# A table maker on GpSimd is woven into its chain of weight sums, and SyncE stores its tables

## The chip, the cores and the metric

The kernel runs on one core of a Trainium2 chip. The metric is the device time of one execution in microseconds. Five engines run side by side and meet only at semaphores: TensorE (PE, matmuls), VectorE (DVE), ScalarE (ACT), GpSimd (POOL) and SyncE (SP), which here only issues DMAs. Each of them takes its instructions in order, so an engine that waits for a semaphore holds everything that is written behind the wait.

## The reference, cut to what matters

One sequence of 512 tokens with 1024 features in float32 passes through three blocks. The third, with the state space mixer, needs tables of powers of a unit complex number for each pair of groups; it is in these tables that the change lies.

```python
def reference(...):
    x = first_block(...)     # pooling mixer, then the first feed-forward (up, down)
    return second_block(...) # forgetting attention + feed-forward, state space mixer + feed-forward

for i in range(2):                                   # in second_block
    h = rmsnorm(x, mix_pre_gain[i])
    m = fox_mixer(h, ...) if i == 0 else s5_mixer(h, ...)
    x = x + rmsnorm(m, mix_post_gain[i])
    h = rmsnorm(x, ffn_pre_gain[i])
    x = x + rmsnorm((silu(h @ w_gate) * (h @ w_up)) @ w_down, ffn_post_gain[i])

# fox_mixer: q, k, v, gate = h @ w_in; softmax attention of 16 heads with a forget bias; * sigmoid(gate); @ w_out
# s5_mixer:  u = h @ w_in; x_t = a * x_(t-1) + B u_t with complex a = mag * exp(i * lam_im * dt), per group;
#            y = Re(C x) + d * u; gelu; gated; @ w_out
```

## The kernel before, in words

All large matrices come from HBM in tiles of 512 KB, each called a slot: 128 partitions of 1024 float32 numbers. The slots of the whole program are numbered in one row: the two pooling slots, UP1 (44) and DN1 (22) of the first feed-forward, V (8), QKG (24) and FO (8) of the attention, UP2 (44) and DN2 (22) of the second feed-forward, then those of the state space mixer and of the last feed-forward. A ring of five places (`RING`) holds them. SyncE loads slot n when TensorE is done with slot n - 5 (`ring_free`, on `slot_mm`); ScalarE writes a rounded copy `w_hi` (L843), VectorE the rest `w_lo` (L1313), and TensorE multiplies in three passes (L2196 to L2198). ScalarE and VectorE split slot n + 3 (`LEAD`) while TensorE is at slot n, and they do so in the same instruction row as the work of the stage.

The attention runs one head pair a round, eight rounds in all: `scores`, three QKG slots (queries, keys, gate), and with them the maximum, the exponential, the transposes and the products with the values of the round before. The eight FO slots are the output product.

GpSimd has three jobs in this part of the program, in this order:

- `up_sums`: 56 DMAs from HBM to HBM (L2173, L2175), copies and additions that make sums of weight tiles for the last feed-forward. Each waits for the landing of the one before (`sum_step`). The first 24 also wait for a slot of UP1, one each. The last 32 wait for slots of QKG, FO and UP2.
- `turn_tables(k)` for k = 0 to 15, between the first 24 sums and the last 32: 40 small instructions that write `turn_new` by doubling, and then the store to `turn_dram` (L2090). `turn_new` is one buffer, so table k begins when the store of table k - 1 has landed (`turn_out`). The tables are read back in the state space mixer (`turn_load`), behind a wait of SyncE for all 16 stores.
- `weight_sums`: 32 more such DMAs (L2157, L2160), each behind a slot, from the fourth slot of UP2 on.

During DN1 and DN2 VectorE and ScalarE also make the other tables of the state space mixer (`tables`, L1666, L1669), which SyncE stores behind waits between its weight loads (`tables_at`).

Of the kernel before, what the change touches and what calls it, by code (L numbers as in the profile page):

```python
# [23 lines left out]
KT = D // P  # L24
# [46 lines left out]
S_V = S_DN1 + DNS  # L71
S_QKG = S_V + KT
# [14 lines left out]
UP_SUMS = 8 * len(SUM_CHUNKS)  # L87
# [40 lines left out]
def last_up_tile(j):  # L128
    return j // 2 + FH * (j % 2)
# [16 lines left out]
def build(nc, dram, out):  # L146
    with ExitStack() as ctx:
# [11 lines left out]
        def sb(name, shape, dt=F32):  # L159
            return at(name, shape, dt, region(int(np.prod(shape)) * (2 if dt == BF16 else 4) // 4))  # L160

        def sem(name):
            return ctx.enter_context(nc.semaphore(name))
# [61 lines left out]
        turn_new = sb("turn_new", [2, 2, NBLK])  # L225
# [132 lines left out]
        turn_dram = nc.dram_tensor("turn_scratch", (KT, P, 2, 4, NBLK), F32, kind="Internal").ap()  # L358
# [30 lines left out]
        slot_mm = sem("slot_mm")  # L389
# [86 lines left out]
        w3_in = [sem(f"w3_in{p}") for p in range(TABS // 2)]  # L476
        q2_in = [sem(f"q2_in{p}") for p in range(TABS)]
        turn_in = [sem("turn_in0"), sem("turn_in1")]
        turn_out = sem("turn_out")
        rotated = sem("rotated")  # L480
        ub_in = [sem(f"ub_in{i}") for i in range(2)]
# [116 lines left out]
        def _(sp):  # L598
            def ring_free(n):
                if n >= RING:  # L600
                    sp.wait_ge(slot_mm, n - RING + 1)

            def load_fm(n, src):
                ring_free(n)
                sp.dma_start(raw[:, n % RING, :], src).then_inc(raw_full[n % RING], 16)

            def load_tm(n, src):
                ring_free(n)
                sp.dma_start(raw[:, n % RING, :].rearrange("p (m c) -> p m c", m=4), src.rearrange("m p c -> p m c"))\
                  .then_inc(raw_full[n % RING], 16)  # L610
# [17 lines left out]
            def load_pairs(first, idx, src):  # L628
                load_tm(first + idx, src[4 * (idx // 4):4 * (idx // 4) + 4, :,
                                         2 * P * (idx % 4):2 * P * (idx % 4) + 2 * P])  # L630
# [10 lines left out]
            def load_gains(q):  # L641
                if POST[q]:
                    sp.wait_ge(yb_done, 4 * q)
                    sp.dma_start(gpost[:, :], gain_row(POST[q])).then_inc(gain_in, 16)
                if PRE[q]:
                    sp.wait_ge(h_tok, 8 * q)
                    sp.dma_start(gpre[:, :], gain_row(PRE[q])).then_inc(gain_in, 16)
# [63 lines left out]
            for idx in range(1, KT):  # L711
                load_pairs(S_V, idx, v_src[2])
                if idx == RING - 1:
                    sp.wait_ge(wf_zero, 1)
                    for c in range(0, P, 2 * HEADS):
                        sp.dma_start(wf_raw[:, :, c:c + HEADS], dram["fox_f"]).then_inc(wf_in, 16)
                        sp.dma_start(bf_col[c:c + HEADS, :], dram["fox_bf"]).then_inc(wf_in, 16)
            for j in range(KT):
                for t, part in enumerate((0, 1, 3)):
                    load_fm(S_QKG + 3 * j + t, dram["fox_in"][4 * j + part])  # L720
            for idx in range(KT):
                load_pairs(S_FO, idx, dram["fox_out"])
                if idx == RING:
                    sp.wait_ge(hs_mm, 2 * KT)
                    load_gains(2)
# [84 lines left out]
            for p in range(PAIRED):  # L810
                n, j = S_PAIRS + 4 * p, last_up_tile(PLAIN + p)
# [9 lines left out]
            for i, src in enumerate(sources):  # L821
                for s in range(PER):
                    n, k = S_DN3 + PER * i + s, 2 * s
# [1179 lines left out]
        def _(pool):  # L2003
            own = Tally(pool, pool_own)

            def tt(out_, a, b, op):
                own.add(pool.tensor_tensor(out_, a, b, op))  # L2007
                own.settle()
# [58 lines left out]
            def turn_tables(k):  # L2067
                pairs = slice(2 * k, 2 * k + 2)
                re, im = turn_new[:, 0, :, :], turn_new[:, 1, :, :]
                if k:  # L2070
                    pool.wait_ge(turn_out, 16 * k)
                own.add(pool.memset(re[:, :, 0:1], 1.0))
                own.add(pool.memset(im[:, :, 0:1], 0.0))
                own.add(pool.tensor_copy(re[:, :, 1], turn8[:, 0, pairs]))
                own.add(pool.tensor_copy(im[:, :, 1], turn8[:, 1, pairs]))
                own.settle()
                for e in range(6):
                    n = 2 ** e
                    last = min(2 * n + 1, NBLK)
                    src, dst, w = slice(1, last - n), slice(n + 1, last), last - n - 1  # L2080
                    m_re = re[:, :, n:n + 1].to_broadcast([P, 2, w])
                    m_im = im[:, :, n:n + 1].to_broadcast([P, 2, w])
                    t1, t2 = turn_t[:, 0, :, 0:w], turn_t[:, 1, :, 0:w]
                    own.add(pool.tensor_tensor(t1, re[:, :, src], m_re, ALU.mult))
                    tt(t2, im[:, :, src], m_im, ALU.mult)
                    tt(re[:, :, dst], t1, t2, ALU.subtract)
                    own.add(pool.tensor_tensor(t1, re[:, :, src], m_im, ALU.mult))
                    tt(t2, im[:, :, src], m_re, ALU.mult)
                    tt(im[:, :, dst], t1, t2, ALU.add)
                pool.dma_start(turn_dram[k // 2][:, :, 2 * (k % 2):2 * (k % 2) + 2, :], turn_new[:, :, :, :])\  # L2090
                    .then_inc(turn_out, 16)

            def s5_parameters():
                v = lambda k: s5s[:, k, :]
# [54 lines left out]
            def weight_sums(start):  # L2149
                quarter = dram["dn3"].rearrange("(q m) p c -> q m p c", q=4)  # L2150
                steps = ((0, quarter[0], False), (2, quarter[1], False), (0, quarter[1], True), (2, quarter[3], True),
                         (1, v_dram[0], False), (1, quarter[3], True), (3, v_dram[1], False), (3, quarter[2], True))
                for t, ((to, src, add), m) in enumerate(itertools.product(steps, range(4))):
                    pool.wait_ge(slot_mm, start + t + 1)
                    pool.wait_ge(sum_step, 16 * (UP_SUMS + t))
                    if add:
                        pool.dma_start(v_dram[to, m], src[m], max_dma_last_dim=4 * FH * P, accum_op=ALU.add)\  # L2157
                            .then_inc(sum_step, 16)
                    else:
                        pool.dma_start(v_dram[to, m], src[m], max_dma_last_dim=4 * FH * P).then_inc(sum_step, 16)  # L2160
            def up_sums():
                gate, val = dram["up3"].rearrange("(j s) p c -> s j p c", s=2)
                lo_k, hi_k = slice(0, T), slice(T, D)
                v4, v1 = v4_v1[:, :, 0], v4_v1[:, :, 1]
                steps = ((v4, val[:, :, lo_k], False), (v1, gate[:, :, lo_k], False), (v4, val[:, :, hi_k], True),
                         (v1, val[:, :, lo_k], True), (v2_v3[0], v1, False), (v2_v3[0], val[:, :, hi_k], True),
                         (v2_v3[1], v2_v3[0], False), (v2_v3[1], gate[:, :, hi_k], True))
                for t, ((to, src, add), (j0, j1)) in enumerate(itertools.product(steps, SUM_CHUNKS)):
                    if t:
                        pool.wait_ge(sum_step, 16 * t)  # L2170
                    dst, src = (a[j0:j1].rearrange("j p c -> p j c") for a in (to, src))
                    if add:
                        pool.dma_start(dst, src, accum_op=ALU.add).then_inc(sum_step, 16)  # L2173
                    else:
                        pool.dma_start(dst, src).then_inc(sum_step, 16)  # L2175
                    yield

            sums = up_sums()
            for t in range(24):
                pool.wait_ge(slot_mm, S_UP1 + 19 + t)  # L2180
                next(sums)
            for k in range(PAIRS // 2):
                turn_tables(k)
            for t in range(UP_SUMS - 24):
                pool.wait_ge(slot_mm, S_QKG + 4 + 28 * t // (UP_SUMS - 24))
                next(sums)
            assert next(sums, None) is None
            weight_sums(S_UP2 + 2)
            for i in range(KT):
# [748 lines left out]
```

## Time and profile before

| | us |
|---|---|
| median of 3 runs (lowest, highest) | 1701.77 (1699.41, 1705.64) |
| profiled execution | 1701.77 |
| its span in the trace | 1699.7 |

| stage | about when, us | what GpSimd does |
|---|---|---|
| DN1 | 340 to 480 | tables 0 to 5 |
| V | 480 to 520 | tables 5 to 8 |
| QKG | 520 to 720 | tables 8 to 15, then sums 25 on |
| FO | 720 to 757 | sums |
| UP2 | 757 to 1020 | sums, then weight sums |
| DN2 | 1015 to 1155 | the last weight sums, to 1091 |

How to read it: busy time counts instructions on the engines; a wait, and the issue of a DMA, is none. So SyncE has no busy time, and where it stands is read from when its DMAs are issued. GpSimd's own DMA issues are listed with the time that they take on it. The chain that ended last is followed back from the end of the program and names at each moment what was waited for. Clock is TensorE's granted clock, 1.00 for 2.4 GHz.

### The profile page before, as it was taken

The page shows a single profiled execution, that of the slowest core. Times are in us where ns is not written, and L with a number is a line of the kernel's source. Part 1 is how long each engine was busy: PE and PEld are TensorE (multiplying, and loading weights), DVE is VectorE, ACT ScalarE, POOL GpSimd, SP SyncE. Part 2 cuts the span into 40 slices and gives each one's busy share as a digit, 9 for nine tenths or more (in the row PEclk, how much of TensorE's full clock was granted, in tenths as well). Part 3 has the DMA queues.
Part 4 walks back from the last instruction along what each step waited for, and adds up shares of the span by engine and source line. Part 5 has one row for each costly group of instructions (what it writes and reads, how often), then busy time and mean ns, then how long its engine had stood idle before and what let it go on. Part 6 is the DMA issues. An engine that isn't in the chain of part 4 may idle for free.

```text
span 1699.7 us, 23595 instructions
## 1 busy us (share of the span) xinstructions
PE 1625.6 (96%) x9069; PEld 1377.9 (81%) x9069; DVE 1102.9 (65%) x1774; ACT 725.5 (43%) x1158; POOL 353.4 (21%) x849
## 2 busy tenths in 40 slices
PE   6489999999999999999999999899999999999998
PEld 5478888888877787778888888688888899999886
DVE  6988666676655676746333336656756677777877
ACT  4455433323344767644222222225224544444554
POOL 2011411147777773111111101000011000000000
PEclk8789999999999999999999999999989999999999
DMA  8922367874342225677777778758884235555664
GB/s 356 380 75 100 123 226 207 180 183 140 108 127 82 74 78 109 199 152 225 193 191 229 186 207 248 165 162 227 253 216 128 87 119 185 181 187 180 196 189 142
DMA packets 173377, 297.20 MB, mean 175 GB/s; under 512 B 31713, under 2 KB 110929, under 8 KB 169938
## 3 DMA queue, kind: packets, MB, share of 16 engines
q1 hardware_dynamic: 137490, 223.34, 39.9%
q0 software_dynamic: 20864, 65.02, 17.1%
q10 hardware_dynamic: 14912, 7.34, 1.7%
q8 instruction: 72, 1.18, 0.3%
q14 instruction: 39, 0.32, 0.1%
HBM read 277.84 MB, written 80.73 MB: 211 GB/s over the span
## 4 chain that ended last, share of the span: by engine, by line
PE 76%; DVE 11%; DMA 7%; ACT 3%; issue 2%; SPq 0%; POOL 0%; ACTq 0%; DVEq 0%
PE bank L2196 23%; PE bank L2197 23%; PE bank L2198 23%; DMA raw<-in_dn 2%; DVE ada L1416 2%; DMA u_scratch<-us 1%; PE bank L2559 1%; DVE w_lo L1313 1%; DMA cc<-in_s_c 1%; PE bank L2532 1%; DVE prod L1667 1%; DVE r_tab L1669 1%; DVE r_tab L1666 1%; DVE htok L1400 1%; ACT w_hi L843 1%
## 5 line engine op out<-in xcount | busy, mean ns | idle before, releaser
L2196 PE MATMUL bank<-hh,w_hi 128*128 128x512 f32 (+1 forms) x1440 | 519.6, 361 | 4.2 <-POOL hl L2191 2.3
L2197 PE MATMUL bank<-hl,w_hi 128*128 128x512 f32 (+1 forms) x1440 | 516.2, 358 | 0.0
L2198 PE MATMUL bank<-hh,w_lo 128*128 128x512 f32 (+1 forms) x1440 | 516.0, 358 | 0.0
L1313 DVE TENSOR_TENSOR w_lo<-raw,w_hi 128x1024 fp32r<-128x1024 f32 x320 | 374.0, 1181 | 200.4 <-ACT w_hi L843 194.8
L843 ACT ACTIVATE w_hi<-raw 128x1024 fp32r<-128x1024 f32 x320 | 325.3, 1022 | 399.1 <-DMA raw<-in_dn 159.3
L2196 PEld LDWEIGHTS bank<-hh,w_hi 128*128 128x128 f32 x1440 | 273.3, 190 | 45.9 <-POOL hl L2191 2.8
L2198 PEld LDWEIGHTS bank<-hh,w_lo 128*128 128x128 f32 x1440 | 273.2, 190 | 40.0
L2197 PEld LDWEIGHTS bank<-hl,w_hi 128*128 128x128 f32 x1440 | 273.4, 190 | 38.4
L2196 PE MATMUL bank<-w_hi,hid 128*128 128x512 f32 x352 | 138.6, 394 | 1.1 <-ACT kt L1004 1.1
L2197 PE MATMUL bank<-w_lo,hid 128*128 128x512 f32 x352 | 137.1, 390 | 0.0
L2198 PE MATMUL bank<-w_hi,hid 128*128 128x512 f32 x352 | 137.1, 389 | 0.0
L1474 DVE TENSOR_TENSOR scr<-scr,bank 128x512 f32<-128x512 f32 x22 | 15.1, 688 | 145.0 <-PE bank L2198 145.0
L939 ACT ACTIVATE scr<-bank,convw 128x512 f32<-128x512 f32 x44 | 34.4, 781 | 136.5 <-PE bank L2198 136.5
L2007 POOL TENSOR_TENSOR turn_new<-turn_t 128x2 f32<-128x2 f32 (+2 forms) x192 | 77.0, 401 | 15.1
L2196 PEld LDWEIGHTS bank<-w_hi,hid 128*128 128x128 f32 x352 | 66.2, 188 | 16.9 <-issue 1.9
L2198 PEld LDWEIGHTS bank<-w_hi,hid 128*128 128x128 f32 x352 | 66.2, 188 | 14.0
L2197 PEld LDWEIGHTS bank<-w_lo,hid 128*128 128x128 f32 x352 | 66.2, 188 | 13.2
L1449 DVE SCALAR_TENSOR_TENSOR scr<-bank,convw,scr 128x511 f32<-128x511 f32 x44 | 33.0, 749 | 62.7 <-ACT scr L939 62.7
L2173 POOL DMA_DIRECT2D v_v_scratch<-in_up x28 | 33.7, 1203 | 191.5 <-DMA v_v_scratch<-in_up 158.3
L2196 PE MATMUL bank<-m_hi,w_hi 128*128 128x256 f32 x228 | 64.5, 283 | 0.0
L2197 PE MATMUL bank<-m_lo,w_hi 128*128 128x256 f32 x228 | 64.5, 283 | 0.0
L2198 PE MATMUL bank<-m_hi,w_lo 128*128 128x256 f32 x228 | 64.5, 283 | 0.0
(353 smaller groups left out, 2593.8 us busy)
## 6 DMA issues: line engine op xcount, KB each, us to landing
raw<-in_up SPq DMA_DIRECT2D x94, 512.0 KB, 3.9
raw<-in_dn SPq DMA_DIRECT2D x55, 512.0 KB, 5.3
ada<-in_ada_w SPq DMA_DIRECT2D x24, 1024.0 KB, 8.4
v_v_scratch<-in_up POOLq DMA_DIRECT2D x30, 768.0 KB, 7.5
v_scratch<-in_dn POOLq DMA_DIRECT2D x24, 704.0 KB, 6.4
raw<-in_fox_in SPq DMA_DIRECT2D x32, 512.0 KB, 3.5
raw<-in_up SPq DMA_DIRECT2D x57, 256.0 KB, 2.9
raw<-in_s_w SPq DMA_DIRECT2D x24, 512.0 KB, 4.1
```

The costliest lines, as they stand in the source:

```text
L843: act.activation(w_hi[:, n % RING, 0:w], raw[:, n % RING, 0:w], ACT.Copy).then_inc(hi_done, 1)
L939: act.activation(scr[:, 2 * s, :], bank[base + (2 * j + s) % 4][:, :], ACT.Identity, scale=convw[:, j, 4 * s + 1:4 * s + 2], bias=convw[:, ...
L1313: dve.tensor_tensor(w_lo[:, n % RING, 0:w], raw[:, n % RING, 0:w], w_hi[:, n % RING, 0:w].bitcast(F32), ALU.subtract).then_inc(lo_done, 1)
L1400: dve.scalar_tensor_tensor(htok[:, b % 2, cols], xt[:, b, cols], rn2[:, b:b + 1], gpre[:, cols], ALU.mult, ALU.mult).then_inc(h_tok, 1)
L1416: dot = dve.tensor_tensor_reduce(wt, wt, csil[:, :], 1.0, 0.0, ALU.mult, ALU.add, accum_out=dots[:, m, 2 * b + t:2 * b + t + 1])
L1449: own.add(dve.scalar_tensor_tensor(c[:, 1:T], b[:, 0:T - 1], convw[:, j, 4 * s:4 * s + 1], c[:, 1:T], ALU.mult, ALU.add))
L1666: own.add(dve.tensor_tensor(view, p1, m1, ALU.mult))
L2007: own.add(pool.tensor_tensor(out_, a, b, op))
L2173: pool.dma_start(dst, src, accum_op=ALU.add).then_inc(sum_step, 16)
L2196: pe.matmul(dst, w_h, r_h, start=first, stop=False, skip_group_check=True)
L2197: pe.matmul(dst, w_h, r_l, start=False, stop=False, skip_group_check=True)
L2198: return pe.matmul(dst, w_l, r_h, start=False, stop=last, skip_group_check=True)
```

## The change

The store of each table moves from GpSimd to SyncE. GpSimd counts `turn_new_done` up when a table is written, and SyncE's `turn_store(n)`, called behind each load of the QKG and FO slots, waits for table n / 2 at every even n and issues its store. Of the 32 sums behind the tables, eight move ahead of them, each behind a slot of V; the other 24 stand between the tables, one behind each even table and two behind each odd one, and wait for no slot any more.

```diff
@@ -476,6 +476,7 @@
         w3_in = [sem(f"w3_in{p}") for p in range(TABS // 2)]
         q2_in = [sem(f"q2_in{p}") for p in range(TABS)]
         turn_in = [sem("turn_in0"), sem("turn_in1")]
+        turn_new_done = sem("turn_new_done")
         turn_out = sem("turn_out")
         rotated = sem("rotated")
         ub_in = [sem(f"ub_in{i}") for i in range(2)]
@@ -715,11 +716,20 @@
                     for c in range(0, P, 2 * HEADS):
                         sp.dma_start(wf_raw[:, :, c:c + HEADS], dram["fox_f"]).then_inc(wf_in, 16)
                         sp.dma_start(bf_col[c:c + HEADS, :], dram["fox_bf"]).then_inc(wf_in, 16)
+            def turn_store(n):
+                if n % 2 == 0:
+                    k = n // 2
+                    sp.wait_ge(turn_new_done, k + 1)
+                    sp.dma_start(turn_dram[k // 2][:, :, 2 * (k % 2):2 * (k % 2) + 2, :], turn_new[:, :, :, :])\
+                      .then_inc(turn_out, 16)
+
             for j in range(KT):
                 for t, part in enumerate((0, 1, 3)):
                     load_fm(S_QKG + 3 * j + t, dram["fox_in"][4 * j + part])
+                    turn_store(3 * j + t)
             for idx in range(KT):
                 load_pairs(S_FO, idx, dram["fox_out"])
+                turn_store(3 * KT + idx)
                 if idx == RING:
                     sp.wait_ge(hs_mm, 2 * KT)
                     load_gains(2)
@@ -2087,8 +2097,7 @@
                     own.add(pool.tensor_tensor(t1, re[:, :, src], m_im, ALU.mult))
                     tt(t2, im[:, :, src], m_re, ALU.mult)
                     tt(im[:, :, dst], t1, t2, ALU.add)
-                pool.dma_start(turn_dram[k // 2][:, :, 2 * (k % 2):2 * (k % 2) + 2, :], turn_new[:, :, :, :])\
-                    .then_inc(turn_out, 16)
+                pool.sem_inc(turn_new_done, 1)
 
             def s5_parameters():
                 v = lambda k: s5s[:, k, :]
@@ -2179,11 +2188,14 @@
             for t in range(24):
                 pool.wait_ge(slot_mm, S_UP1 + 19 + t)
                 next(sums)
+            for t in range(KT):
+                pool.wait_ge(slot_mm, S_V + 1 + t)
+                next(sums)
             for k in range(PAIRS // 2):
                 turn_tables(k)
-            for t in range(UP_SUMS - 24):
-                pool.wait_ge(slot_mm, S_QKG + 4 + 28 * t // (UP_SUMS - 24))
                 next(sums)
+                if k % 2:
+                    next(sums)
             assert next(sums, None) is None
             weight_sums(S_UP2 + 2)
             for i in range(KT):
```

On SyncE, at the loads of QKG (`raw<-in_fox_in`, 128x1024) and FO (`raw<-in_fox_out`): `slot_mm` is TensorE's count of finished slots. Before:

```order
L609 DMA raw<-in_fox_in 128x4x256 [waits slot_mm] x3
L605 DMA raw<-in_fox_in 128x1024 [waits slot_mm] x24
L609 DMA raw<-in_fox_out 128x4x256 [waits slot_mm] x6
L644 DMA gpost<-gain_scratch 128x1024 [waits yb_done,hs_mm]
L647 DMA gpre<-gain_scratch 128x1024 [waits h_tok]
L609 DMA raw<-in_fox_out 128x4x256 [waits slot_mm] x2
```

And after, first at the beginning of QKG:

```order
L610 DMA raw<-in_fox_in 128x4x256 [waits slot_mm] x3
L606 DMA raw<-in_fox_in 128x1024 [waits slot_mm]
L723 DMA turn_scratch<-turn_new 256x1x128 [waits turn_new_done]
L606 DMA raw<-in_fox_in 128x1024 [waits slot_mm] x2
L723 DMA turn_scratch<-turn_new 256x1x128 [waits turn_new_done]
L606 DMA raw<-in_fox_in 128x1024 [waits slot_mm] x2
```

then at the end of FO:

```order
L723 DMA turn_scratch<-turn_new 256x1x128 [waits turn_new_done]
L610 DMA raw<-in_fox_out 128x4x256 [waits slot_mm]
L645 DMA gpost<-gain_scratch 128x1024 [waits yb_done,hs_mm]
L648 DMA gpre<-gain_scratch 128x1024 [waits h_tok]
L610 DMA raw<-in_fox_out 128x4x256 [waits slot_mm]
L723 DMA turn_scratch<-turn_new 256x1x128 [waits turn_new_done]
L610 DMA raw<-in_fox_out 128x4x256 [waits slot_mm]
L606 DMA raw<-in_up 128x1024 [waits slot_mm] x7
```

A store with its wait for GpSimd now stands behind the first QKG load and behind every second load from there, sixteen in all; the last stands ahead of FO load 7.

On GpSimd, where the first table begins (`v_v_scratch` are the sums, `pool_own` is GpSimd's own count). Before:

```order
L2173 DMA v_v_scratch<-in_up 128x2x512 [waits sum_step,slot_mm] x2
L2173 DMA v_v_scratch<-in_up 128x3x512 [waits sum_step,slot_mm] x3
L2072 MEMSET turn_new 128x2
L2073 MEMSET turn_new 128x2
L2074 COPY turn_new<-turn_102 128x2
```

And after:

```order
L2182 DMA v_v_scratch<-in_up 128x2x512 [waits sum_step,slot_mm] x2
L2182 DMA v_v_scratch<-in_up 128x3x512 [waits sum_step,slot_mm] x5
L2182 DMA v_v_scratch<-in_up 128x2x512 [waits sum_step,slot_mm] x2
L2184 DMA v_v_scratch<-v_v_scratch 128x3x512 [waits sum_step,slot_mm] x4
L2082 MEMSET turn_new 128x2
L2083 MEMSET turn_new 128x2
```

Between table 1 and table 2 there stand now two sums:

```order
L2097 TENSOR_TENSOR turn_t<-turn_new 128x2x31 [waits pool_own]
L2017 TENSOR_TENSOR turn_t<-turn_new 128x2x31
L2017 TENSOR_TENSOR turn_new<-turn_t 128x2x31 [waits pool_own]
L2184 DMA v_v_scratch<-v_v_scratch 128x2x512 [waits pool_own,sum_step]
L2184 DMA v_v_scratch<-v_v_scratch 128x2x512 [waits sum_step]
L2082 MEMSET turn_new 128x2 [waits turn_out]
```

Eight sums have moved ahead of the first table, and the store is gone from this row.

## Rows read from the trace of the kernel before

**Rows 1.** The page: busy time of each engine, and the chain's shares.
```profile
PE 1625.6 (96%) x9069; PEld 1377.9 (81%) x9069; DVE 1102.9 (65%) x1774; ACT 725.5 (43%) x1158; POOL 353.4 (21%) x849
PE 76%; DVE 11%; DMA 7%; ACT 3%; issue 2%; SPq 0%; POOL 0%; ACTq 0%; DVEq 0%
```
**Rows 2.** TensorE's waits, 330 to 760 us: for whom, us, times, longest.
```profile
PE bank L2196 <- DVE w_lo L1313: 2.6, 2, 2.5
```
**Rows 3.** Busy time in a stretch of the attention, then clock, DMA share, GB/s.
```profile
560.00:660.00 100.00, 100.00 (x581) 79.56 (x580) 72.94 (x178) 72.16 (x144) 70.83 (x217) 1.00 0.25 80
```
**Rows 4.** The chain of waits at the end of FO: start, us, what.
```profile
744.17 9.96 DMA raw<-in_fox_out
754.15 1.07 ACT w_hi L843
...
756.52 0.50 PE bank L2196
```
**Rows 5.** The chain again, at the transposes of two successive rounds.
```profile
560.10 2.18 PE bank L2532 x20
584.87 2.18 PE bank L2532 x20
```
**Rows 6.** SyncE's queue in order of time: start, us to the last issue's end, count.
```profile
497.53 0.35 SPq L605 DMA_DIRECT2D raw<-in_fox_in  x1
...
530.17 6.29 SPq L605 DMA_DIRECT2D raw<-in_fox_in  x2
...
560.13 117.90 SPq L605 DMA_DIRECT2D raw<-in_fox_in  x15
...
716.53 0.37 SPq L609 DMA_DIRECT2D raw<-in_fox_out  x1
...
738.73 0.37 SPq L609 DMA_DIRECT2D raw<-in_fox_out  x1
```
**Rows 7.** TensorE in order of time, the last matmul of V slot 0.
```profile
483.51 0.39 PE L2198 MATMUL bank<-w_hi,hl 128*128 128x512 f32 x1
```
**Rows 8.** GpSimd in order of time: sums 25, 32, 33, 56, first and last weight sum.
```profile
652.03 1.36 POOL L2173 DMA_DIRECT2D v_v_scratch<-in_up  x1
...
700.65 0.73 POOL L2175 DMA_DIRECT2D v_v_scratch<-v_v_scratch  x1 [5.10 <-DMA v_v_scratch<-v_v_scratch]
706.31 0.74 POOL L2175 DMA_DIRECT2D v_v_scratch<-v_v_scratch  x1 [4.93 <-issue]
...
878.30 1.14 POOL L2173 DMA_DIRECT2D v_v_scratch<-in_up  x1 [5.18 <-DMA v_v_scratch<-in_up]
884.59 0.56 POOL L2160 DMA_DIRECT2D v_scratch<-in_dn  x1 [5.15 <-DMA v_v_scratch<-in_up]
...
1090.99 0.81 POOL L2157 DMA_DIRECT2D v_scratch<-in_dn  x1 [9.06 <-DMA v_scratch<-in_dn]
```
**Rows 9.** Busy time as in rows 3, over tables 8, 12 and 15.
```profile
517.70:528.80 11.10, 11.10 (x50) 9.19 (x50) 2.69 (x5) 5.25 (x8) 8.92 (x41) 1.00 0.13 47
...
582.80:599.20 16.40, 16.40 (x107) 12.72 (x106) 11.98 (x22) 10.79 (x16) 14.19 (x41) 1.00 0.20 65
...
638.20:651.40 13.20, 13.20 (x83) 9.93 (x82) 9.45 (x28) 8.01 (x13) 10.93 (x41) 1.00 0.12 41
```
**Rows 10.** Landing of GpSimd's table stores; then DMA groups: count, KB, median us.
```profile
DMA to landing us min/median/max: 2.2/2.7/4.6
raw<-in_fox_out SPq DMA_DIRECT2D x8, 512.0 KB, 4.7
k_scratch<-kt SPq DMA_DIRECT2D x8, 120.0 KB, 2.8
```
**Rows 11.** Busy time as in rows 3, in DN1 and in DN2.
```profile
340.00:480.00 140.00, 137.71 (x727) 112.89 (x726) 96.68 (x137) 46.45 (x79) 97.21 (x247) 1.00 0.53 146
1015.00:1155.00 140.00, 132.91 (x684) 108.68 (x684) 81.90 (x110) 37.62 (x59) 7.83 (x11) 0.98 0.73 195
```
**Rows 12.** Behind DN2's longest wait, as in rows 3; and the wait, as in rows 2.
```profile
1106.00:1110.00 4.00, 4.00 (x34) 2.95 (x34) 0.34 (x1) 0.36 (x1) 0.00 (x0) 0.50 0.99 290
PE bank L2372 <- DVE ya L1334: 5.9, 1, 5.9
```

Busy times in a stretch stand in the order TensorE, its weight loads, VectorE, ScalarE, GpSimd, each with its count of instructions.

## The prediction, made before the changed kernel ran

> **What bounds the kernel now.** I read the page first, then who TensorE waits for, the stretches one by one, and the queues of SyncE and GpSimd row by row. The page gives TensorE 96% busy, and 76% of the chain that ended last lies on it [rows 1]. Between 330 and 760 us, where the change happens, its longest entry in the list of waits is 2.6 us for a weight tile [rows 2], and from 560 to 660 it is busy all the time [rows 3]. So there is nothing near the change worth removing, and what counts is whether it makes TensorE wait. The chain shows how near that is: the last weight load of the attention output (FO load 7) is issued at 744.17, lands 9.96 us later, and TensorE runs again at 756.52, right behind its split [rows 4]. That load has no slack.
>
> TensorE sets the pace of the slots. One round of attention is three slots and takes 24.7 us (560.10 to 584.87) [rows 5], 8.2 us a slot. SyncE issues QKG load 0 at 497.53 and 15 more in the 118 us from 560 to 678, each as TensorE frees a place in the ring [rows 6]. It never waits for GpSimd.
>
> **What is removed, added, moved.** GpSimd's 16 tables stood in one row behind sum 24, with 32 sums behind them. They now begin behind sum 32, which waits for V slot 7, and the last 24 sums stand among them: one behind each even table, two behind each odd one. A table's store is now issued by SyncE, which waits for table k behind weight load 2k of the 32 loads of QKG and FO; every later weight load is queued behind that wait. So the last 31 of these loads are held to GpSimd's pace. For an unchanged time a table would have to be done every two slots, 16.5 us, and the first soon after 498.
>
> *When table 0 is done.* V slot 0 ends with the matmul at 483.51 [rows 7], so the first of the eight sums goes out at 484. The same eight sums were issued from 652.03 to 700.65, each on the landing of the one before: 48.6 us [rows 8]. So the eighth is issued at 532.6, and table 0 starts at 533.4, behind its issue of 0.73. How long a table takes, from its first memset to the issue of its store, goes with VectorE beside it: 11.1 us where VectorE was busy for 2.69, 16.4 us where it was busy for 11.98, 13.2 us with 9.45 [rows 9]. About 10 us + 0.43 of VectorE's busy time is my line through these and the five tables between them (at 9.45 it gives 14.1, at 11.98 15.2). At 533 VectorE has little to do, as the weights it would split are not there: 11.1 us, and table 0 is done at 544.5. SyncE has then stood at the wait since 498; QKG load 1, which TensorE wants at 530, when slot 0 ends [rows 6], goes out at 545.
>
> *The pace after it.* In the rounds VectorE is busy for 73 of 100 us [rows 3]; the same work stretched from 24.7 to about 29 us a round is 62%, and d = 10 + 0.43 x 0.62 d gives 13.6 us a table. Bounds: 11.1 us (VectorE nearly idle) and 16.4 us (the slowest row). I take 13.6, which lies nearest to the 13.2. Before tables 1, 3, ... 15 (eight times) GpSimd waits for the store of the table before, as turn_new is one buffer: 2.7 us from issue to landing, and 0.5 for SyncE to wake and issue, together 3.2. A store of this tile from SyncE is not in the trace; the bounds are the 2.2 and 4.6 us of GpSimd's own stores, and SyncE's store of nearly the same size took 2.8 [rows 10]. Before tables 2, 4, ... 14 (seven times) GpSimd issues a sum, waits for its landing and issues the next: sums 33 to 56 went out from 706.31 to 878.30, 23 steps of 7.5 us [rows 8], and 0.7 to the table's start, 8.2. That wait covers the store's.
> Table 15 is then done at 544.5 + 15 x 13.6 + 8 x 3.2 + 7 x 8.2 = 544.5 + 204 + 25.6 + 57.4 = 831.5 us.
>
> The Trainium skill, page "DMA: Bandwidth & Descriptors", section "Latency and other measured facts", gives about 0.6 us to the first byte for a DMA that SyncE issues and about 1 us for one of GpSimd. By it the moved store would be 0.4 us quicker, an estimate of 3 us over eight waits, and the forecast 3 us lower. No row has the same store from both engines.
>
> *The end of the stall.* FO load 7 stands behind the store of table 15 and is issued at 831.5 + 0.5. Its landing took 9.96 us, with a sum in flight [rows 4], and 4.7 us in the median of its kind [rows 10]. A sum is issued at that moment here too, so 10. Then 2.4 us from landing to TensorE, as in rows 4: 844.4, against 756.5. The stall is 87.9 us. TensorE itself is not later than that. QKG slot 23 needs the split of FO load 1 (table 12, at about 776, and 8 us) and the rest of its matmuls, and ends at about 791. From its end to that of FO slot 0 it was 22.2 us (FO loads 4 and 5, which wait for them, at 716.53 and 738.73), and 5.4 more to FO slot 2 (744.17) [rows 4, 6]: 819, twelve before table 15 is done.
>
> *What comes back.* (a) In the first down projection (340 to 480) the tables no longer run beside VectorE's own. TensorE was busy for 137.7 of 140 us there [rows 11]; I count 1 us of the 2.3 (bounds 0 and 2.3). (b) GpSimd's last sum, issued at 1090.99 [rows 8], was still beside the second down projection, which does the same work and kept TensorE busy for 132.9 of 140 us at a clock of 0.98 [rows 11], with one wait of 5.9 us [rows 12]. The 32 weight sums go at 6.7 us each (884.59 to 1090.99) [rows 8] and now start with UP2's fourth slot, at about 890 by the slots: they end near 1097, but TensorE comes 88 us later and finds that stretch free of them. I count 5 us, bounds 0 and 7.6. (c) After the last wait TensorE restarts cold: in 1106 to 1110, behind a wait, 0.50 (1.2 of 2.4 GHz) was granted [rows 12], 2 us lost in 4.
> The V loads get sums beside them. They are issued five slots ahead, which hides a few us of slower landing; without that lead each would cost its excess.
>
> Sum: 87.9 - 1 - 5 + 2 = +83.9. The profiled execution took 1701.77 us with a span of 1699.7, and is the median of the three, so 1701.8 + 83.9, about **1785 us**, 5% slower.
>
> **Rivals.**
> 1. *The ring covers it, and the kernel is faster.* If GpSimd made a table in two slots' time, SyncE would hardly stand, and (a) and (b) alone would stay: 1696 us. For it: the loads run five slots, 41 us, ahead. Against it: this decides at 16.5 us a table from 498 on. Table 0 is done 47 us behind load 0, and a table with its share of sums and stores takes (204 + 25.6 + 57.4) / 15 = 19.1 us, so that 15 tables bring SyncE 39 us further behind. Even tables of 11.1 us would need 16.6.
> 2. *Tables at the light pace.* With weights late, VectorE stands still for long, and all tables take 11.1 us: 37.5 us less, 1747 us. Against it: VectorE's work in a round doesn't shrink, only its share.
> 3. *TensorE goes slow as well.* Each round now holds a wait or two, and behind one the granted clock was 0.50 [rows 12]. If it is 0.75 in the mean, a round takes 24.7 / 0.75 = 32.9 us where GpSimd allows 1.5 x 19.1 = 28.7, and 4.2 us in eight rounds give +34: 1819 us. Two starts of 4 us at half clock in each round (28.7 us) would just be free. The Trainium skill, "TensorE: Matmul & The Clock Gate", section "HAM oscillation — how this bites in real kernels", speaks for this rival: where each tile waits for its load, each starts at the slow clock again. The trace of before has no round with such waits that could show it.
> 4. *The wait is never felt*, because the tables are made before SyncE comes to them: 1702 us. The order of GpSimd's instructions excludes it, since they stand behind the sum that waits for V slot 7, and four slots before that ends QKG load 0 is out.
>
> **Chances.** Forecast 0.80 (its own range 1760 to 1810), rival 2 0.06, rival 3 0.11, rival 1 0.02, rival 4 0.01. Low end: 14 of the 37 us of rival 2, a landing of 4.7 for 10, 4 more of (a) and (b), and sums at 6.7 for 7.5 us: 1785 - 14 - 5 - 4 - 6, about 1755. High end: tables at 14.6 us (the formula at 73%, +15), first sums 5 us later beside the V loads, and half of rival 3: 1822. A difference under 0.5% can't be told from none here. Faster by over 0.5%: 0.02; within 0.5%: 0.02; slower: 0.96.
>
> **What would show it.** SyncE's wait for the tables should lead its list and first end near 545; tables 0 and 15 should be done near 545 and 832, 19 us apart in the mean; TensorE should be idle for 80 to 90 us between 530 and 845, with a clock under 1.00 in places; FO load 7 should go out near 832; and the second down projection should be without its 5.9 us wait. Stores that SyncE issues without standing, or a TensorE that stays busy through the rounds, would make the prediction wrong.

## The result, and the profile after

The changed kernel takes 1768.38 us in the median (1761.46 to 1771.65) against 1700.59 before, a ratio of 1.0395 with an interval of 1.0347 to 1.0444: slower, 17 us under the forecast of 1785 and inside its range. The profiled execution took 1772.11 us with a span of 1770.4, so the two traces differ by 70.3 us in time and 70.7 in span.

The page after, as in [rows 1]: busy time of each engine, and the chain's shares.

```profile
PE 1642.2 (93%) x9069; PEld 1392.5 (79%) x9069; DVE 1101.8 (62%) x1774; ACT 725.6 (41%) x1158; POOL 306.5 (17%) x833
PE 73%; POOL 9%; DMA 7%; DVE 6%; issue 3%; ACT 2%; POOLq 0%; ACTq 0%; SPq 0%; DVEq 0%; PEldq 0%
```

GpSimd held nearly nothing of the chain before and holds 9% now, though it does less than before: it is not busier, it is waited for. First in TensorE's waits, then in SyncE's (engine and line, waited for, us in total, times, longest). TensorE's are those of 480 to 860 us, SyncE's those of the whole span:

```profile
PE bank L2208 <- DVE w_lo L1323: 33.1, 2, 24.5
PE bank L2518 <- DVE qk L1802: 22.2, 4, 10.8
PE bank L2585 <- DVE qf L1792: 9.5, 3, 3.5
PE bank L2585 <- DVE sq_lo L1790: 5.1, 1, 5.1
...
SPq L606 <- PE bank L2210: 553.2, 119, 21.5
SPq L723 <- POOLq L2100: 294.2, 16, 49.0
```

In [rows 2] the longest wait was 2.5 us. Now there are four rows that add up to 70 us. Only the first names a weight tile; the others name VectorE's small operations on queries and keys. They stand in the same row of instructions as the splits, behind a split that waits for its load, so it is the same wait under other names. (In experiment 1, where SyncE does not wait, none of the four lines is above 1.9 us.) SyncE's own row says whom it stands for: L723 is the store of a table, 294.2 us in 16 waits, none left out.

SyncE's queue (start, us to the last issue's end, count), at the beginning and at the end of the stall, which answers to [rows 6]:

```profile
499.99 0.35 SPq L606 DMA_DIRECT2D raw<-in_fox_in  x1
549.37 0.57 SPq L723 DMA_DIRECT2D turn_scratch<-turn_new  x1
549.98 1.10 SPq L606 DMA_DIRECT2D raw<-in_fox_in  x2
564.03 0.57 SPq L723 DMA_DIRECT2D turn_scratch<-turn_new  x1
564.64 1.10 SPq L606 DMA_DIRECT2D raw<-in_fox_in  x2
...
828.85 0.52 SPq L723 DMA_DIRECT2D turn_scratch<-turn_new  x1
829.41 0.61 SPq L610 DMA_DIRECT2D raw<-in_fox_out  x1
```

Nothing is issued for 49 us behind load 0. From then on a store is followed by two loads at once, where the loads before came one by one as TensorE freed places. The ring has room; SyncE has not come to it.

Busy time by stretch, columns as in [rows 3] (TensorE, its weight loads, VectorE, ScalarE, GpSimd, clock, DMA share, GB/s); the second is table 1, and the last is DN2 in its new place, to be held against [rows 11]:

```profile
480.00:560.00 80.00, 54.86 (x237) 44.68 (x238) 17.47 (x24) 14.22 (x20) 23.86 (x79) 0.84 0.53 127
551.60:564.00 12.40, 6.76 (x18) 5.05 (x18) 4.04 (x6) 7.46 (x11) 10.47 (x40) 0.57 0.39 147
...
560.00:660.00 100.00, 76.29 (x389) 60.52 (x388) 57.39 (x136) 55.27 (x108) 64.66 (x216) 0.89 0.47 115
...
480.00:835.80 355.80, 285.27 (x1456) 226.37 (x1456) 174.12 (x390) 168.27 (x316) 206.45 (x671) 0.91 0.48 125
...
1085.00:1225.00 140.00, 140.00 (x731) 115.99 (x731) 87.63 (x118) 40.34 (x62) 0.81 (x1) 1.00 0.53 150
```

From 480 to the split of FO load 7 in the kernel before:

```profile
480.00:756.50 276.50, 270.33 (x1446) 215.30 (x1444) 170.96 (x388) 166.76 (x314) 142.49 (x426) 0.99 0.42 115
```

The two stretches differ by 79.3 us, but they don't begin at the same point of the work: at 480 the changed kernel was 2.5 us late already, with ten more matmuls of DN1 to do. Begun at 482.6, its stretch holds the 1446 matmuls of the one before, in 353.2 us with 283.3 busy. So the same work took 76.7 us longer. TensorE stood for 6.2 us in it before and for 69.9 now, which is 63.7 of the 76.7. The other 13.0 are the same matmuls at a lower clock: 283.3 us of busy time instead of 270.3, at 0.91 in the mean.

*Where the 70.7 us are made.* SyncE issues the same loads in both kernels, and the difference of their times is the lag at that point of the program:

| point | before | after | lag |
|---|---|---|---|
| QKG load 0 | 497.53 | 499.99 | 2.5 |
| last FO tile split | 756.46 | 835.79 | 79.3 |
| DN2 begins (`b_raw` load) | 1021.55 | 1100.38 | 78.8 |
| behind DN2 (four `in_s_w` loads) | 1160.18 | 1228.34 | 68.2 |
| end of the span | 1699.7 | 1770.4 | 70.7 |

So there is one loss, between load 0 and the end of FO, one gain, of 10.6 us in DN2, and nothing else above 2.5 us.

### The profile page after: what moved, and what is told of

The parts are those of the page before. It is cut to its first block, busy times and chain, and to the rows that moved or that the text cites. A ratio compares the mean times of both kernels' runs of the same rounds, so it can differ in the third digit from the quotient of the medians.

```text
span 1770.4 us, 23587 instructions
## 1 busy us (share of the span) xinstructions
PE 1642.2 (93%) x9069; PEld 1392.5 (79%) x9069; DVE 1101.8 (62%) x1774; ACT 725.6 (41%) x1158; POOL 306.5 (17%) x833
## 4 chain that ended last, share of the span: by engine, by line
PE 73%; POOL 9%; DMA 7%; DVE 6%; issue 3%; ACT 2%; POOLq 0%; ACTq 0%; SPq 0%; DVEq 0%; PEldq 0%
PE bank L2208 23%; PE bank L2209 22%; PE bank L2210 22%; POOL turn_new L2017 3%; POOL turn_t L2017 2%; DVE ada L1426 2%; DMA v_v_scratch<-v_v_scratch 2%; POOL turn_t L2097 1%; POOL turn_t L2094 1%; PE bank L2705 1%; DMA v_v_scratch<-in_up 1%; DMA raw<-in_fox_out 1%; PE bank L2700 1%; PE bank L2389 1%; DMA turn_scratch<-turn_new 1%
## 5 line engine op out<-in xcount | busy, mean ns | idle before, releaser
L2209 PEld LDWEIGHTS bank<-w_lo,hid 128*128 128x128 f32 x352 | 66.1, 188 | 13.4
L2017 POOL TENSOR_TENSOR turn_new<-turn_t 128x2 f32<-128x2 f32 (+2 forms) x192 | 62.7, 326 | 15.0
```

Of the source, the lines that this page charges most:

```text
L2209: pe.matmul(dst, w_h, r_l, start=False, stop=False, skip_group_check=True)
```

## The experiments

All were run with the kernel before on the same chip; ratios are against it. "Behind DN2" below is the time from the `b_raw` load to the four `in_s_w` loads, 138.6 us before and 128.0 after.

**1. The order alone: GpSimd stores its tables itself.** The order of sums and tables is the changed kernel's; the store goes back to GpSimd, and SyncE waits for no table. (Not shown: `turn_store` and its semaphore go too.)

```diff
-                pool.sem_inc(turn_new_done, 1)
+                pool.dma_start(turn_dram[k // 2][:, :, 2 * (k % 2):2 * (k % 2) + 2, :], turn_new[:, :, :, :])\
+                    .then_inc(turn_out, 16)
-                    turn_store(3 * j + t)
-                turn_store(3 * KT + idx)
```

> The changed order of GpSimd's work, but GpSimd stores each table itself as before, and SyncE has no waits for it. Theory A (the loss is SyncE's waits for the tables, ahead of the weight loads): the stall is gone, TensorE is not idle in QKG and FO, table 15 is stored near 865 us and nobody waits for it; the sums end near 880 as before, the second down projection keeps its wait; 1697 to 1705 us. Rival B (the moved sums and tables cost by themselves, through transfers beside the V and QKG loads): over 1715 us. Rival C (a slow clock in the attention costs): no idle time, so no slow clock, same as A.

Measured: 1692.41 us, ratio 0.9958 (0.9939 to 0.9978), 4.6 us below the expected span of times. The whole loss is gone, with GpSimd as late as ever: its stores go out from 555.3 to 850.0. SyncE's queue, and the stretch of [rows 3]:

```profile
501.13 95.81 SPq L605 DMA_DIRECT2D raw<-in_fox_in  x14
...
560.00:660.00 100.00, 100.00 (x574) 79.18 (x574) 72.62 (x178) 71.64 (x141) 70.72 (x203) 1.00 0.50 124
```

GpSimd's tables and sums as such, in the place where the change puts them, cost TensorE nothing. The loss lies in who waits for them. This kernel is slightly faster than the one before, by 0.2 to 0.6%. Its profiled lag is -1.1 us behind DN2 and -4.1 at the end. TensorE's wait for `hl` in the state space mixer is 0.4 us there and 2.3 before; where the other microsecond or two come from is open.

**2. The store alone: the order before, SyncE stores.** Tables begin in DN1 again.

```diff
-            for t in range(KT):
-                pool.wait_ge(slot_mm, S_V + 1 + t)
-                next(sums)
             for k in range(PAIRS // 2):
                 turn_tables(k)
+            for t in range(UP_SUMS - 24):
+                pool.wait_ge(slot_mm, S_QKG + 4 + 28 * t // (UP_SUMS - 24))
                 next(sums)
-                if k % 2:
-                    next(sums)
```

> GpSimd's order as before (all tables behind sum 24, then 32 sums), but SyncE stores them behind every second load as in the change. Theory A with the pace as the cause: a table and its store take 13.2 + 2.2 = 15.4 us where two slots give 16.5, and table 0 is long done when SyncE comes, so SyncE hardly stands: under +10 us in QKG and FO. The sums start near 750 for 652 and reach through the second down projection, so its wait stays or grows: 1700 to 1715 us. Rival D (any wait for GpSimd on SyncE's queue costs, whatever the pace): over 1730 us.

Measured: 1718.79 us, ratio 1.0114 (1.0084 to 1.0144), 4 us above the expected span of times. SyncE's waits for tables, GpSimd's for SyncE's stores (us, times), and TensorE's longest, whose matmul is at 1200.51:

```profile
SPq L723 <- POOLq L2100: 75.4, 14, 8.8
...
  POOL turn_new L2082: 160.1, 15
...
PE bank L2687 <- DMA ub<-u_scratch: 9.5, 1, 9.5
```

SyncE waits for 75.4 us here too, and it costs next to nothing: none of the 14 is longer than 8.8 us, one slot, and the last FO load goes out at 745.87 against 744.17. Table 0 was ready before SyncE came to it. Each wait alone is covered by loads that are five slots ahead. What costs is the other direction. GpSimd went on as soon as its own store had landed; now it waits 160 us for SyncE to take them, its sums start 87 us late (739.4 for 652.03), and the last weight sum goes out at 1199.5, beside the state space mixer. There TensorE waits 9.5 us for a small read, `ub`, instead of 1.0, and 3.1 us for `htok` instead of 0.3. The lag is 0.7 us at the `in_s_w` loads behind DN2 and 14.9 at the end. That the late sums are the cause of these waits is read from their standing side by side; no run tests it.

**3. Shorter tables.** The changed kernel with one of the six doubling steps of each table; the rest of a table is left at 1.0 (by one memset ahead of the sums, not shown), so its values are not those of the reference.

```diff
-                for e in range(6):
+                for e in range(1):
```

> The changed kernel, but each table is made by one doubling step and not six (the rest of the table is left at 1.0, so part of the computation is left out): a table takes about 2.6 us for 13. It tells what table 0's late start costs from what the pace costs. Theory A: the first wait of SyncE stays (till about 541 us, TensorE idle for some 16 to 25 us once), no other; the sums end early and the second down projection is free of them (-10): about 1710 us. If the pace did not matter it would stay near 1768.

Measured: 1707.93 us, ratio 1.0046 (1.0029 to 1.0063). The first store goes out at 539.34, ten microseconds earlier than in the changed kernel. SyncE's waits, then TensorE's in 480 to 860:

```profile
SPq L723 <- POOLq L2100: 70.4, 6, 41.8
...
PE bank L2210 <- DVE w_lo L1323: 17.0, 1, 17.0
PE bank L2587 <- DVE sq_lo L1790: 3.7, 1, 3.7
```

What remains is the part that stands before any table, the eight V sums. From 560 to 757 TensorE is busy for 194.65 of 197 us, at a clock of 1.00. A first store 42 us behind load 0 costs 17.8 us of lag at DN2's beginning (1039.35), 10.6 of them come back in DN2, and the pace costs nothing when GpSimd is quick enough. With quick tables SyncE refills the ring behind its late start.

**4. The sums behind the tables.** The changed kernel with its 24 last sums behind table 15.

```diff
                 turn_tables(k)
+            for t in range(24):
                 next(sums)
-                if k % 2:
-                    next(sums)
```

> The changed kernel, but the 24 sums that stand between the tables stand behind them. The seven waits for a sum's landing (64 us in the trace of the changed kernel) leave GpSimd's row ahead of table 15, replaced by 2.2 us each for the store. Theory A: table 15 near 780 for 829, stall 30 us for 79; the sums end near 960 and the weight sums lie across the second down projection, so the gain there is gone: about 1730 us. If the tables' own compute alone set the stall (rival: the sums' landings are hidden), it would stay near 1765.

Measured: 1739.35 us, ratio 1.0238 (1.021 to 1.0266), 9 above the expected. Table 15 is stored at 785.3 (expected 780); from 544.94 on that is 16.0 us from store to store, GpSimd's wait for SyncE included, where the changed kernel took 18.6 (549.37 to 828.85). The lag is 40.7 us at the beginning of DN2, against 78.8: 38 us less for a last table that is 43.5 earlier. To be out when the kernel before issues FO load 7, from a first table at 549, each could take 13.0 ((744 - 549) / 15), no more than the arithmetic of a table alone. The sums end late again (1169.5), so little of DN2 comes back: 135.8 us.

**5. DN2 without sums, in the kernel before.** The last twelve weight sums move behind GpSimd's work in the state space mixer. (Not shown: `weight_sums` takes a first and a last sum as arguments.)

```diff
-            weight_sums(S_UP2 + 2)
+            weight_sums(S_UP2 + 2, 0, 20)
             for i in range(KT):
                 ...
+            weight_sums(S_UP2 + 2, 20, 32)
```

> The kernel before, with its last 12 weight sums (from the 21st on, which ran beside the second down projection) moved behind GpSimd's work in the state space mixer. Nothing else changes. Theory E (the 10.7 us that the changed kernel gains in the second down projection are the contention of its loads with these sums): the wait of 5.9 us and the low clock there go, about 10 us less: 1690 us, if the last feed-forward does not feel the sums. Rival F (the gain has another cause, for instance the long wait ahead): no difference, 1700 us.

Measured: 1699.51 us, ratio 0.9995 (0.9973 to 1.0016). The gain that I expected is not there. Landing of DN2's weight loads between its first load and the first one behind it (group, count, KB, median us), in this kernel and then, by itself, in the kernel before:

```profile
raw<-in_dn SPq DMA_DIRECT2D x15, 512.0 KB, 5.4
```

```profile
raw<-in_dn SPq DMA_DIRECT2D x15, 512.0 KB, 6.9
```

DN2 did give 10.6 us (128.0 for 138.6). At the load of the last part of the mixer this kernel was ahead by 9.9 us (1275.95 against 1285.84). The moved sums then run from 1274 to 1348. The eight loads there take 39.03 us instead of 35.11, and the first six of UP3 38.81 instead of 35.39:

```profile
1280.05 39.03 SPq L609 DMA_DIRECT2D raw<-in_s_w  x8
1324.15 38.81 SPq L605 DMA_DIRECT2D raw<-in_up  x6
```

At UP3's 512 KB loads of 1365.56 the lead is 2.5, and 2.4 are left at the end. The price of a sum beside a stage short of DMA time moves with the sum.

**6. The sums back into DN2, in the changed kernel.** The weight sums are gated 20 slots later.

```diff
-            weight_sums(S_UP2 + 2)
+            weight_sums(S_UP2 + 22)
```

> The changed kernel, with its 32 weight sums held back by 20 slots, so that the 22nd goes out about when the second down projection begins, as before the change. Theory E: the gain of 10.7 us goes again, 1775 to 1780 us. Rival F: it stays at 1768 us.

Measured: 1774.51 us, ratio 1.0432 (1.0401 to 1.0464), 6 us above the changed kernel. The time behind DN2 is 139.4 us again. Two of its waits are back:

```profile
PE bank L2208 <- ACT kt L1014: 3.6, 1, 3.6
PE bank L2384 <- DVE ya L1344: 3.0, 1, 3.0
```

So the 10.6 us that the changed kernel wins are those of the sums, and not a property of TensorE's late arrival. It came to DN2 4.9 us earlier (`b_raw` at 1095.44 instead of 1100.38), 1.8 of them already in DN1, which is why the total is not 11 us worse. Free of sums, in the changed kernel and in experiments 3, 5 and 7, it takes 127.95 to 128.04 us; with them, before and in experiments 1, 2, 4 and this one, 135.3 to 139.4.

**7. Sums inside the tables, GpSimd stores.** The kernel before, with three sums inside each table from table 6 on, so that a table's arithmetic runs while a sum is in flight.

```diff
                 for e in range(6):
+                    if k >= 6 and e in (0, 3, 5):
+                        next(sums, None)
...
             for k in range(PAIRS // 2):
+                if k == 6:
+                    pool.wait_ge(slot_mm, S_V + 4)
                 turn_tables(k)
-            for t in range(UP_SUMS - 24):
-                pool.wait_ge(slot_mm, S_QKG + 4 + 28 * t // (UP_SUMS - 24))
-                next(sums)
+            for _ in sums:
+                pass
```

> A version meant to beat both: tables on GpSimd from the first down projection on and stored by GpSimd, as before; from table 6 on (V and QKG) a sum goes out inside each table at three places, so that each landing is hidden by the table's instructions. No wait of SyncE for GpSimd. The sums end near 700 us for 878, the weight sums run behind UP2's slots, bound by their landings from 803 to about 1015, and the second down projection is free of them: 1688 to 1693 us by theory E. By rival F 1700 us.

Measured: 1692.57 us, ratio 0.9961 (0.9942 to 0.9979). The weight sums end at 1011.6 and DN2 is the short one. Of the 10.6 us the profiled execution keeps 6.6: it came to DN2 2.6 later, and waits 4.4 for GpSimd in the mixer (2.3 before):

```profile
PE bank L2199 <- POOL hl L2194: 4.4, 1, 4.4
```

Experiments 1 and 7 both beat the kernel before by about 0.4% and can't be told from each other.

## Why the prediction was right, and where its terms were off

The mechanism was the one forecast and holds under tests: take the wait from SyncE and all is regained (experiment 1), shorten the tables and the stall shrinks to what the late start costs (3), take the sums out from between them and the time falls by 29 us (4). The sum was 13.6 us too high for the profiled execution (+83.9 against +70.3). By its steps:

- *Table 0.* Forecast done at 544.5, stored at 549.37. The first V sum went out at 486.65, 2.6 late (the lag of 2.5 was there already), and the eight took 52.0 us instead of 48.6: beside V's own loads the landing of one was waited for 12.81 us. The table itself took 10.0 us (11.1 forecast), with no other engine at work.

```profile
486.65 1.51 POOL L2182 DMA_DIRECT2D v_v_scratch<-in_up  x1 [127.77 <-PE bank L2210]
495.88 1.22 POOL L2182 DMA_DIRECT2D v_v_scratch<-in_up  x1 [7.72 <-DMA v_v_scratch<-in_up]
509.91 1.14 POOL L2182 DMA_DIRECT2D v_v_scratch<-in_up  x1 [12.81 <-DMA v_v_scratch<-in_up]
...
538.67 0.73 POOL L2184 DMA_DIRECT2D v_v_scratch<-v_v_scratch  x1 [4.89 <-DMA v_v_scratch<-v_v_scratch]
539.39 0.12 POOL L2082 MEMSET turn_new<- 128x2 f32 x1
```

- *The tables.* 15 x 13.6 = 204 forecast, 198 measured, 13.2 in the mean. The line of 10 us + 0.43 of VectorE's busy time, drawn through [rows 9], holds in the mean: VectorE was busy for 57% of 560 to 660, not 62%, and that gives 10 / (1 - 0.43 x 0.57) = 13.2. Single tables lie up to 2 us off it: table 6 took 11.4 us beside 7.8 us of VectorE, where the line gives 13.4.
- *The stores.* 3.2 us each forecast, 2.2 measured, eight times: 17.6 for 25.6. In GpSimd's order of time, between table 0's store (549.37 on SyncE) and table 1:

```profile
549.86 0.81 POOL L2184 DMA_DIRECT2D v_v_scratch<-v_v_scratch  x1 [0.57 <-POOL turn_new L2017]
551.60 0.10 POOL L2082 MEMSET turn_new<- 128x2 f32 x1 [0.92 <-DMA turn_scratch<-turn_new]
564.51 0.75 POOL L2184 DMA_DIRECT2D v_v_scratch<-v_v_scratch  x1 [0.56 <-POOL turn_new L2017]
570.95 0.70 POOL L2184 DMA_DIRECT2D v_v_scratch<-v_v_scratch  x1 [5.69 <-DMA v_v_scratch<-v_v_scratch]
571.65 0.12 POOL L2082 MEMSET turn_new<- 128x2 f32 x1
```

  GpSimd's wake is inside the 2.2, and SyncE's 0.5 was counted twice: once in the landing, once beside it. The landing by itself, SyncE's store in the changed kernel, and then, by itself, GpSimd's store of the same tile in the same order (experiment 1):

```profile
DMA to landing us min/median/max: 2.1/2.1/2.7
```

```profile
DMA to landing us min/median/max: 2.2/2.3/6.0
```

  The Trainium skill, "DMA: Bandwidth & Descriptors", section "Latency and other measured facts", puts the first byte at about 0.6 us from SyncE and about 1 us from GpSimd. The sign agrees here; between these two medians it is 0.2 us and not 0.4, with the issue itself counted in (0.52 us on SyncE, 0.75 on GpSimd).
- *The sums between.* 7 x 8.2 = 57.4 forecast, 64 measured: the gaps were 7.6 to 8.2 us behind a sum of two scratch tensors and over 10 behind one that reads `in_up` (from 598.09 to 608.48). The forecast used the mean of all kinds.
- Together table 15 was stored at 828.85 for 831.5. Four terms were off by 4.9, -6, -8 and +6.6 and nearly cancelled. That it came within 3 us is in part luck.
- *The last load.* FO load 7 went out at 829.41 for 832 and was split from 833.47, 4.1 us later. I had taken 10, the landing of [rows 4], and the median of its kind, 4.7 [rows 10], was the better choice. It was FO load 6 that landed slowly, issued at 817.86. The chain of waits at the end of the stall (start, us, what):

```profile
817.86 13.21 DMA raw<-in_fox_out
831.09 1.07 ACT w_hi L853
832.18 1.24 DVE w_lo L1323
833.46 0.80 PE bank L2208
834.26 0.43 PE bank L2209
```

  This landing of 13.2 us was nearly free: load 7 was split at 835.8 in any case, and TensorE, back at 833.46, found it ready without a further wait. The landing was mis-sized here: 5.9 us of the 8.6 by which the stall ended earlier than forecast.
- *TensorE's idle time.* The prediction named 80 to 90 us as a sign, as if the whole stall were idle. It was 69.9 us: 13.0 us of the stall were filled by matmuls at the lower clock. The length of the stall does not hang on this, but the sign as it was named did not come.
- *(a) DN1.* One microsecond of gain was forecast, and the changed kernel was 2.9 us later at the end of it. Neither is an effect. The program up to there is the same in the changed kernel and experiments 1, 3, 4 and 6, and its load at that point went out at 450.37, 451.11, 447.17, 446.33 and 448.54; before it was 447.51. In experiments 2, 5 and 7, which keep the tables in DN1 as before, it was 449.38, 448.51 and 447.96. So GpSimd's tables beside VectorE's cost nothing there that these traces could tell from their scatter of 5 us.
- *(b) DN2.* 5 forecast with bounds of 0 and 7.6, 10.6 measured: the step whose bound was wrong. The window of [rows 11] itself holds 9.8 us: 7.1 in which TensorE was not busy, and 2% of 132.9, 2.7 us, at a lower clock. My upper bound left out most of the second part, and the 5 were less than the one wait of 5.9 us [rows 12]. Experiments 5 and 6 give the price of the sums there as 10.6 and 11.4.
- *(c) The clock.* 2 us forecast behind the last wait, and the lag fell by 0.5 from the end of the stall to DN2. The chain above shows the cold start, its matmuls 0.43 us apart where the warm ones are 0.23 apart (838.73 to 838.96). But the kernel before restarts cold at the same place, behind its wait of 2.5 us, and had paid for it already:

```profile
753.44 0.80 PE L2196 MATMUL bank<-w_hi,vo_hi 128*128 128x512 f32 x1 [2.50 <-DVE w_lo L1313]
754.03 0.63 PE L2197 MATMUL bank<-w_lo,vo_hi 128*128 128x512 f32 x1
754.46 0.63 PE L2198 MATMUL bank<-w_hi,vo_lo 128*128 128x512 f32 x1
```

- Behind DN2 the lag grew by 2.5 us, which was not in the sum.

In numbers: -7.6 at the end of the stall (with DN1's term), -2.5 for the clock, -5.6 in DN2, +2.5 behind it, together -13.2 of the 13.6.

*The rivals.* Rival 3, TensorE slow as well, did not come, and its premise came in part: the mean clock was 0.91 where it needed 0.75. The Trainium skill, "TensorE: Matmul & The Clock Gate", section "HAM oscillation — how this bites in real kernels", says that a kernel in which each tile waits for its load starts each at the slow clock. The trace agrees for seven of the ten waits in the list of 480 to 860 us: behind them the matmuls are 0.43 us apart, and 0.57 was granted over table 1. Behind the other three they are 0.23 apart, and the 100 us of rounds had 0.89. The lower clock between these waits filled idle time: TensorE still stood for 69.9 of the 353.2 us, and what cost the time was GpSimd's row, 279.5 us from table 0 to table 15, in which no term is TensorE's. Rival 2, light-pace tables of 11.1 us, holds for table 0 (10.0 us) and for the last one (11.1), beside which VectorE was idle or nearly so; table 1 already took 12.4 (551.60 to 564.03), and the fifteen 13.2 in the mean. Rivals 1 and 4 fall with SyncE's 16 waits. In experiment 2, where the tables are early, a part of rival 1 is seen: waits of up to a slot that TensorE doesn't feel.

## What to carry to other kernels

A wait put into a queue that feeds a ring is not a wait of that one instruction: from there on all loads run at the pace of the engine waited for, so compare that engine's period with the ring's (18.6 us against 16.5 here) and its first result with the moment the queue comes to it (49 us). If the engine is the slower one, both add: 49 + 15 x 2.1, about 81 us of delay at the last wait by this estimate, for a measured lag of 79.3. If it is the faster one, the ring's lead takes part of the first wait: 42 us of it cost only 17.8 in experiment 3. A producer with one buffer, coupled to a consumer that comes by rarely, loses in the other direction too: experiment 2 made SyncE's waits harmless, but GpSimd stood for 160 us and its sums began 87 us later. And when background copies leave a stage, ask which stage gets them; they have to be paid for by one that isn't short of DMA time, or beside arithmetic of their own engine.

## What the runs showed of the hardware that I had not expected

- Copies and additions from HBM to HBM, of 704 KB each and one at a time, make a stage of 138.6 us out of one of 128.0, although the DMA engines' mean share in DN2 is only 0.73 with them [rows 11]; without them it is 0.53. The median landing of a 512 KB load rises from 5.4 to 6.9 us, and TensorE feels it through the rows of the engines that split the weights: in the kernel before, VectorE's split at 1086.15 had waited 11.4 us for `w_hi` and so for a tile of `in_dn`; 15 us of table work and then `ya` stand behind it, and for `ya` TensorE waits 5.9 us.
- The short stage repeats closely: 127.95 to 128.04 us in the changed kernel and in experiments 3, 5 and 7, while the first load behind DN1's goes out within 4.8 us in five executions of the same instructions up to there, of which 1.5 us are there when DN1's loads begin (314.77 to 316.29).
- GpSimd's small operations take longer the more VectorE does beside them, and one line gives the mean in both traces: 10.0 us for a table beside idle engines, 13.2 in the mean beside 57% of VectorE. ScalarE's busy time rises and falls with VectorE's in these stretches, and no run parts the two.
